# A pooling mixer's windowed means, moved from band matmuls to shifted adds on a transposed U

## What was changed

U is now computed transposed, with the weights stationary and 512 tokens moving, as the other chunks are. ScalarE adds the bias and writes it as fp32 into a buffer that has 16 columns of the preceding tokens in front. VectorE builds the window sums by log2(w) shifted adds (1, 2, 3 and 4 for windows 2, 4, 8 and 16), corrects the first 16 tokens of a sequence by a small table, and forms mean minus token in one more operation. The band matrices, their two start-up loads and the band matmuls with their copies from PSUM are gone.

```diff
-    ptm_d = dram("ptm", [128, 8 * 128])
-    ptf_d = dram("ptf", [128, 4 * 128])
+    corr_d = dram("corr", [128, 64])
...
-    UC, _ = A.new([1024], BF16)
+    UCY, _ = A.new([8, 16], F32)
+    CORR, _ = A.new([4, 16], F32)
...
-    U4, _ = A.new([4, 1024], BF16)
+    UB, _ = A.new([4, 528], F32)
...
-    dma("sp", FT[:, 0:2, :].rearrange("p a b -> p (a b)"), ptm_d, "c_ptm")
-    cp(PTM.rearrange("p a b -> p (a b)"), FT[:, 0:2, :].rearrange("p a b -> p (a b)"))
-    dma("sp", F(2), ptf_d, "c_ptf")
-    cp(PTF[:, 0, :, :].rearrange("p a b -> p (a b)"), F(2))
-    tt(PTF[:, 1, :, :].rearrange("p a b -> p (a b)"), F(2), PTF[:, 0, :, :].rearrange("p a b -> p (a b)"), ALU.subtract)
+    dma("sp", CORR.rearrange("p a b -> p (a b)"), corr_d, "c_corr")
...
         def pool_u(pg):
-            for hh in range(2):
-                W = wload(("wA", l, CH_U + 2 * pg + hh))
-                cb = pg * 256 + hh * 128
-                bank = hh
-                for i in range(i_k, GT):
-                    pairs = [(Xg[dc][:, i * 128:(i + 1) * 128], W[:, dc, :]) for dc in range(DC)]
-                    pairs.append((R1, ROWB[:, 128 + cb:128 + cb + 128]))
-                    mm(PS(bank)[:, i * 128:(i + 1) * 128], pairs)
-                cp(U4[:, i_k:, cb:cb + 128], PS(bank)[:, ck:].rearrange("p (a b) -> p a b", a=GT - i_k), eng="act")
+            w = POOL_WINDOWS[pg]
+            nsteps = {2: 1, 4: 2, 8: 3, 16: 4}[w]
+            for cc in range(2):
+                cu = 2 * pg + cc
+                bank = cu % 2
+                hchunk(CH_U + cu, bank, ck)
+                ua = UB[:, ubs["n"] % 2, :]
+                ubs["n"] += 1
+                tb = [UB[:, 2, :], UB[:, 3, :]]
+                act(ua[:, 16 + ck:], PS(bank)[:, ck:], AF.Identity, bias=col(74 + cu))
+                if g >= 1:
+                    cp(ua[:, 0:16], UCY[:, cu, :], eng="dve")
+                else:
+                    memset(ua[:, 0:16], 0.0)
+                if g < NG - 1:
+                    if g == 0:
+                        ts(UCY[:, cu, :], ua[:, 512:528], FLAG[:, 0:1], ALU.mult)
+                    else:
+                        cp(UCY[:, cu, :], ua[:, 512:528], eng="dve")
+                if carry_only:
+                    continue
+                lo = 0 if g >= 1 else 16 + ck
+                src = ua
+                sh = 1
+                for st_ in range(nsteps):
+                    dst = tb[st_ % 2]
+                    lo2 = lo + sh
+                    tt(dst[:, lo2:], src[:, lo2:], src[:, lo2 - sh:528 - sh], ALU.add)
+                    src, lo, sh = dst, lo2, sh * 2
+                if g == 1:
+                    tt(src[:, 16:32], src[:, 16:32], CORR[:, pg, :], ALU.mult)
+                stt(c(DF[:, pg % 2, cc, :]), src[:, 16 + cf:], 1.0 / w, ua[:, 16 + cf:], ALU.mult, ALU.subtract)
 
         def pool_mix(pg):
-            for cc in range(2):
-                cb = pg * 256 + cc * 128
-                dbank = 2 + cc
-                for i in range(i_f, GT):
-                    pairs = []
-                    if not (g == 0 and i == 0):
-                        prev = UC[:, cb:cb + 128] if i == 0 else U4[:, i - 1, cb:cb + 128]
-                        pairs.append((prev, PTM[:, pg, :]))
-                    cur = U4[:, i, cb:cb + 128]
-                    if g == 1 and i == 0:
-                        pairs.append((cur, PTF[:, 0, pg, :]))
-                        pairs.append((cur, PTF[:, 1, pg, :]))
-                    else:
-                        pairs.append((cur, PTM[:, 4 + pg, :]))
-                    mm(PS(dbank)[:, i * 128:(i + 1) * 128], pairs)
-                cp(c(DF[:, pg % 2, cc, :]), c(PS(dbank)), eng="dve")
             s_ = small["wp"] % 2
...
             if g == 0:
                 ts(VP[:, 0, :, :], VP[:, 4, :, :], FLAG[:, 0:1], ALU.mult)
-                ts(UC, U4[:, 3, :], FLAG[:, 0:1], ALU.mult)
             else:
                 cp(VP[:, 0, :, :], VP[:, 4, :, :], eng="dve")
-                cp(UC, U4[:, 3, :], eng="dve")
```

More of the change, by code:

```diff
@@ L30 @@
 LN_EPS = 1e-5
-NCOL = 74
+NCOL = 82
 NA = 35
@@ L269, in build_program @@
     R1, _ = A.new([128], BF16)
-    PTM, _ = A.new([8, 128], BF16)
-    PTF, _ = A.new([2, 4, 128], BF16)
     ONES, _ = A.new([128], BF16)
@@ L585, in layer_group @@
             drain(2)
+        ubs = {"n": 0}
         def pool_u(pg):
-            for hh in range(2):
-                W = wload(("wA", l, CH_U + 2 * pg + hh))
-                cb = pg * 256 + hh * 128
-                bank = hh
-                for i in range(i_k, GT):
-                    pairs = [(Xg[dc][:, i * 128:(i + 1) * 128], W[:, dc, :]) for dc in range(DC)]
-                    pairs.append((R1, ROWB[:, 128 + cb:128 + cb + 128]))
-                    mm(PS(bank)[:, i * 128:(i + 1) * 128], pairs)
-                cp(U4[:, i_k:, cb:cb + 128], PS(bank)[:, ck:].rearrange("p (a b) -> p a b", a=GT - i_k), eng="act")
@@ L776, in _const_tables @@
         ptf[:, pg, :] = (np.where((j <= t) & (j >= t - w + 1), 1.0 / cnt, 0.0) - (j == t)).astype(np.float32)
-    return bucket, mask.reshape(128, 512), ptm.reshape(128, 1024), ptf.reshape(128, 512)
+    corr = np.ones((4, 16), np.float64)
+    for pg, w in enumerate(POOL_WINDOWS):
+        tt_ = np.arange(16)
+        corr[pg] = w / np.minimum(tt_ + 1, w)
+    corr_first = np.broadcast_to(corr.reshape(1, 64), (128, 64)).astype(np.float32).copy()
+    return bucket, mask.reshape(128, 512), corr_first
 def _layer_weights(inp, l):
@@ L821, in _layer_weights @@
         cols[:, 58 + dch] = np.asarray(inp["ln_bias"][l], np.float32)[128 * dch + p]
+    for j in range(8):
+        cols[:, 74 + j] = b_in[2304 + 128 * j + p]
     rows = np.concatenate([b_in[1152:1280], b_in[2304:3328]]).astype(np.float32)
@@ L841, in _run_layers @@
     nc = _get_prog(nl)
-    bucket, mask01, ptm, ptf_first = _const_tables()
+    bucket, mask01, corr_first = _const_tables()
     rel_bias = np.asarray(inp["rel_bias"], np.float32)
@@ L851, in _run_layers @@
     biasT = biasT.reshape(8, 128, 512)
-    ptf_std = ptm.reshape(128, 8, 128)[:, 4:8, :].reshape(128, 512)
+    corr_std = np.ones((128, 64), np.float32)
     lw = [_layer_weights(inp, l) for l in layers]
@@ L881, in _run_layers @@
             "cols": np.ascontiguousarray(cols), "rows": rows,
-            "biasT": biasT, "mask01": mask01, "ptm": ptm,
-            "ptf": ptf_first if first else ptf_std,
+            "biasT": biasT, "mask01": mask01,
+            "corr": corr_first if first else corr_std,
             "flag": np.full((128, 8), 0.0 if first else 1.0, np.float32),
```

## The program it belongs to

```python
def multiscale_pool(u, w_pool, pool_scale):
    # POOL_WINDOWS = (2, 4, 8, 16): trailing mean over w positions, minus the token
    ug = u.reshape(B, S, 4, 256).astype(jnp.float32)
    cs = jnp.cumsum(ug, axis=1)
    for g, w in enumerate(POOL_WINDOWS):
        c = cs[:, :, g]
        lagged = jnp.pad(c[:, :S - w], ((0, 0), (w, 0), (0, 0)))
        count = jnp.minimum(t + 1, w).astype(jnp.float32)[None, :, None]
        means.append((c - lagged) / count)
    diff = (jnp.stack(means, axis=2) - ug).astype(u.dtype)
    mixed = jnp.einsum('bsgc,gcd->bsgd', diff, w_pool)
    return mixed.reshape(B, S, 1024) * pool_scale

h = jnp.einsum('bsd,dc->bsc', x, w_in) + b_in      # 2048 -> 4352 columns
q, k, v, g_attn, u_pool, g_pool = jnp.split(h, SPLIT_POINTS, axis=-1)
b = multiscale_pool(u_pool, w_pool, pool_scale) * jax.nn.silu(g_pool)
```

## The kernel as it stood

| what | value |
| --- | --- |
| time, median of 2 runs | 3479.57 us (3473.35 to 3485.8) |
| the profiled execution's own time | 3467.69 us |
| its span, slowest of 8 cores | 3466.1 us (cores 3450.6 to 3466.1) |
| TensorE matmul busy | 2913.3 us (84%), 22138 matmuls |
| VectorE busy | 1453.8 us (42%) |
| ScalarE busy | 1119.6 us (32%) |
| bytes moved by DMA | 440.56 MB, mean 127 GB/s |
| chain that ended last | PE 66%, DMA 18%, ACT 7%, issue 5%, DVE 4% |

### One profiled run, no edit

The page is one execution under the profiler, slowest core; times in us unless marked ns, Lnnn a source line. Parts: engine busy times, 40 slices in busy tenths (PEclk is TensorE's granted clock), DMA queues, the critical chain, the costliest instruction groups (busy, mean ns, idle before and its releaser), DMA issues.

```text
span 3466.1 us, 59368 instructions; the slowest of 8 cores (3450.6 to 3466.1 us)
## 1 busy us (share of the span) xinstructions
PE 2913.3 (84%) x22138; PEld 1743.2 (50%) x22138; DVE 1453.8 (42%) x2133; ACT 1119.6 (32%) x1983; POOL 522.2 (15%) x987
## 2 busy tenths in 40 slices
PE   3878889989987688998898557899889888998895
PEld 2644464446456455544644545554464446445642
DVE  2522552554255235235525512523552535245426
ACT  2521441253134135224412412522441234124313
POOL 0111112101211210210121121021012111210120
PEclk9989999999999999999999757999999989999997
DMA  7789659856988975885598898488658865876684
GB/s 154 146 152 151 110 94 134 133 94 110 140 134 137 159 131 84 135 139 98 99 144 138 148 163 136 77 142 138 105 92 142 140 115 91 136 133 129 127 145 109
DMA packets 156328, 440.56 MB, mean 127 GB/s; under 512 B 17424, under 2 KB 48656, under 8 KB 156048
## 3 DMA queue, kind: packets, MB, share of 16 engines
q0 software_dynamic: 142512, 412.42, 73.9%
q1 hardware_dynamic: 13536, 24.34, 2.2%
HBM read 840.67 MB, written 8.39 MB: 245 GB/s over the span
## 4 chain that ended last, share of the span: by engine, by line
PE 66%; DMA 18%; ACT 7%; issue 5%; DVE 4%; POOL 0%; ACTq 0%; DVEq 0%; SPq 0%; POOLq 0%
PE psum L322 62%; DMA arena<-wG 7%; ACT arena L335 6%; DMA arena<-wA 5%; DMA arena<-wO 3%; PE psum L526 3%; DMA arena<-xT 2%; DVE arena L339 2%; DVE arena L358 1%; PE psum L675 1%; PE psum L673 1%; DMA arena<-biasT 1%; DVE arena L368 1%; ACT arena L363 1%; POOL arena L310 0%
## 5 line engine op out<-in xcount | busy, mean ns | idle before, releaser
L322 PE MATMUL psum<-arena 128*128 128x128 bf16 (+3 forms) x20266 | 2743.3, 296 | 473.7 <-ACT arena L335 238.7
L322 PEld LDWEIGHTS psum<-arena 128*128 128x128 bf16 x20266 | 1607.1, 101 | 1549.2 <-issue 591.8
L335 ACT ACTIVATE arena<-arena 128x512 f32<-128x512 f32 (+8 forms) x900 | 516.6, 602 | 625.6 <-DVE arena L358 458.1
L358 DVE SCALAR_TENSOR_TENSOR arena<-arena,psum 128x512 f32<-128x512 f32 (+3 forms) x352 | 216.2, 615 | 915.3 <-ACT arena L335 583.1
L339 DVE TENSOR_TENSOR arena<-arena 128x512 f32<-128x512 f32 (+10 forms) x930 | 552.5, 615 | 93.0 <-ACT arena L335 51.9
L335 ACT ACTIVATE arena<-psum 128x512 bf16<-128x512 f32 (+4 forms) x480 | 267.4, 575 | 893.0 <-PE psum L322 607.9
L310 POOL DMA_DIRECT2D arena<-wA x396 | 210.1, 531 | 1767.4 <-PE psum L322 1351.1
L335 ACT ACTIVATE arena<-psum,arena 128x512 f32<-128x512 f32 (+8 forms) x464 | 290.4, 626 | 540.7 <-PE psum L322 409.4
L358 DVE SCALAR_TENSOR_TENSOR arena<-arena 128x512 f32<-128x512 f32 (+4 forms) x360 | 223.4, 620 | 552.9 <-ACT arena L335 515.5
L368 DVE RECIPROCAL arena<-arena 128x512 f32<-128x512 f32 (+3 forms) x88 | 256.7, 2917 | 72.6 <-ACT arena L335 72.6
L526 PE MATMUL psum<-arena 128*128 128x128 bf16 (+1 forms) x1520 | 178.3, 259 | 16.2 <-ACT arena L335 14.4
(11 more groups left out here) (14 smaller groups left out, 96.0 us busy)
## 6 DMA issues: line engine op xcount, KB each, us to landing
arena<-wA POOLq DMA_DIRECT2D x396, 512.0 KB, 6.1
arena<-wG POOLq DMA_DIRECT2D x176, 512.0 KB, 6.9
arena<-wO POOLq DMA_DIRECT2D x176, 512.0 KB, 6.1
arena<-xT SPq DMA_DIRECT2D x48, 256.0 KB, 5.0
arena<-wE POOLq DMA_DIRECT2D x176, 64.0 KB, 4.1
outT<-arena SPq DMA_DIRECT2D x32, 256.0 KB, 2.1
arena<-wP POOLq DMA_DIRECT2D x44, 128.0 KB, 6.7
arena<-pT POOLq DMA_DIRECT2D x11, 256.0 KB, 7.2
```

Source lines behind the costliest of these rows:

```text
L322: inst = e.matmul(out, lhsT=lhsT, rhs=rhs, start=(i == 0), stop=(i == n - 1))
L335: S_.add(eng, lambda e: e.activation(out=out, in_=in_, func=func, scale=scale, **kw), reads=rd, writes=[out])
L358: S_.add(eng, lambda e: e.scalar_tensor_tensor(out=out, in0=in0, scalar=scalar, in1=in1, op0=op0, op1=op1), reads=rd, writes=[out])
```

## Measured

Faster: a run takes 2.0% less time than it did.

| what | before | after |
| --- | --- | --- |
| ratio of the times, 95% interval | 1 | 0.980 (0.977 to 0.984) |
| time, median | 3479.57 us | 3415.21 us |
| span of the profiled execution, median of 8 cores | 3458.3 us | 3404.5 us |
| matmuls | 22138 | 17322 |
| VectorE busy, slowest core | 1453.8 us | 1618.4 us |

The account below looks back on a forecast made before the run. The prediction held that TensorE sets the pace where the change acts; 84 us from full groups, minus 16 for weights, plus 4 from narrower groups and 5 at the start, gave 77 us, about 3402 us, between 3370 and 3442.

Parts of the forecast that it names:

- the gain of a full group: Each of eight full groups: some 10 to 11 us less TensorE time, 84 us in all, minus 2 us each for weights.
- TensorE sets the pace of the stage: Pool stage: TensorE paces it, one middle step taking 17.20 us, 16.42 us of it for 188 matmuls.
- The gain from the third U chunk on: Full group's pool stage: 3.0 us less in each of three middle steps, about 1 us each from two further places.
- A middle step: Pool stage, three times a group: 17.20 us becomes 68 wide matmuls, about 14.2 us, 3.0 us less.
- the second pair of U chunks: Full group's pool stage: the second pair of U chunks gives about 1 us.
- The first pair of U chunks: Pool stage: gives nothing, as the matmuls behind it already waited 1.39 us for ScalarE and will only wait longer.
- Late weights: Pool steps: 2.23 MB in 14.2 us, 157 GB/s, is what full queues reach; 2 us off per full group, 16 us.
- VectorE's longer chain: Pool stage: up to five operations of 0.69 us more per chunk; worst step some 11 of 14.2 us, off the path.
- The rival in the prediction: Pool steps: VectorE's sums and ScalarE's queue make TensorE wait 4 us more per step, ending near 3520 us; slower given 0.03.
- The three narrower groups of the halo: Three groups narrower than the full ones: already bound by their loads, giving some 4 us together.
- The start: Start of the kernel: the table load of 4.27 us on the chain and its cast go, 5 us.

## Looking back

### What the prediction had right, and what it sized wrongly

**The main cause.** The kernel works through eight full groups of 512 tokens. The change made the pool stage of each, from the last attention gate chunk to the last pool gate chunk, 6.56 us shorter (79.65 to 73.09 us; a chunk is the matmuls of 128 output columns), and moved nothing else: the attention, embedding-gate and output-projection stages agree within 0.13 us. Most of it is the band matmuls and the wait in front of them: leaving these out of the kernel before, with U as it was, took 5.65 us off the stage. Computing U wide, with the band matmuls kept, took off 1.62 us. Of the 5.65 us, 2.63 us were a wait for another channel group's copy, which a different layout of U, tried on the kernel before, removed by itself.

The prediction was 3402 us, 77 us less and 2.2% faster. Measured were 3415 us and a ratio of 0.980 (0.977 to 0.984): 64 us less by the medians, about 60 against the larger number of runs of the kernel before, 54 between the traces. Whether the gain is over 2%, to which the prediction gave 0.58, that interval leaves open. The mechanism and the direction held. The step that failed is the gain of a full group: 8.5 us net were forecast (10.5 of work, less 2 for weights), 6.56 us were measured, nearly all of the difference in the term for work; and two smaller terms gave nothing. Term by term:

- **TensorE sets the pace of the stage, and the gain is its removed work: right.** Work and the waits that hung on it, 9.4 us per group, went: 0.35 us in each of eight U chunks (3.80 to 3.45 us), 1.87 us in three of the gate chunks behind band matmuls (5.32 to 3.45 us) and 0.95 us in the fourth.
- **The gain from the third U chunk on, put at 10 to 11 us per group and summed as 10.5: too large by about 1.8 us.** This is the term that failed most. The first two chunks aside, 9.4 - 0.7 = 8.7 us went. Two errors are in the forecast. It priced a wide matmul at 0.208 us, from 48 in a 10 us window, but such a count takes in the matmuls that the window's edges cut; the distance of chunk ends gives 3.45 / 16 = 0.2156 us. A middle step of 68 then takes 14.66 us in place of 14.2, which makes 1.4 us over three steps. And the second pair of U chunks belongs to the first of these three steps and was added once more, 1 us. That 11 was rounded down to 10.5 gave 0.5 us back, by luck.
- **The first pair of U chunks gives nothing, since TensorE waits for ScalarE behind it: right in the sum, short in the cause.** The first two chunks gained 0.7 us; the third, which should have gained 0.35 us, went from a mean of 4.15 to 4.66 us, so 0.86 us came back there. The wait for ScalarE did grow, because ScalarE, busy with the end of the attention and the layer norm that was put off, begins to read the first U chunk 19.2 us into the stage before and 19.3 us after. And in 14 of the 64 groups in the trace the granted clock behind that wait fell to 0.50, which was not foreseen. With U on four PSUM banks in place of two the wait went, no third chunk ran slow, and the stage fell by another 1.59 us.
- **Late weights, put at 2 us per group: right, though the size was an allowance and not worked out.** TensorE's waits for weights rose from 0.08 to 1.08 us; with four loads fewer in a group they fell to 0.04 us and the stage by 1.76 us.
- **VectorE's longer chain stays off the path: right.** Without its 20 adds the stage took 72.96 us in place of 73.09 us. The rival in the prediction, that VectorE and ScalarE hold TensorE by 4 us a step, is ruled out for VectorE; ScalarE holds it mainly at the third U chunk.
- **The three narrower groups of the halo, held to be bound by their loads, give 4 us together: wrong.** Their pool stages, and that of the group that only carries state, changed by +1.5, -1.4, -0.8 and +0.2 us (difference of the medians over eight cores), no gain beyond their scatter.
- **The start gives 5 us, as a table load and its cast go: wrong.** The table load of 4.27 us left the chain, and others grew. In the first chain of the kernel after, the loads of the attention's bias tables follow directly:

```profile
44.16 4.96 DMA arena<-biasT
...
62.12 11.06 DMA arena<-biasT
```

  The first attention matmul moved from 80.5 to 78.9 us (medians of eight cores), and the end of the first attention stage stayed, 148.3 and 148.5 us.

So 8 x 6.56 = 52.5 us stand where the sum had 68 (84 for work, less 16 for weights), and nothing that rises above the scatter where it had 9.

### What to carry to other kernels

Price a matmul by the distance of two events that each close a chunk, not by a count in a window, whose edges cut matmuls on both sides. Before a stage is rewritten, ask of each wait in it whether the waiting instruction reads what it waits for: here a new layout of one buffer gave 2.6 us by itself, where the whole change gave 6.6. When a stage is made shorter on the pacing engine, look at once at its entry and its loads, because the work ahead of it and the weights keep their times: 2.8 of the 9.4 us came back, and in trials by themselves one more pair of PSUM banks took 1.6 us off the stage and four loads fewer 1.8 us.

### What the runs showed of the hardware that was not expected

A wait of 2.27 us at the third U chunk of the faster stage was followed by windows with a granted clock of 0.50 and 0.70, the first of these with 6 matmuls in 2 us where later ones have 11; a wait of 2.35 us in the middle of the stage by 0.62 over 4 us. Seventeen chunks took 7.3 to 7.9 us in place of 3.45 us in this way, behind waits of 2.0 to 2.6 us; five waits of 1.4 to 2.2 us left the clock at 1.00, so a wait of about 2 us sometimes costs its own length and sometimes, with the slow stretch behind it, nearly twice that. The Trainium skill describes such drops under "TensorE: Matmul & The Clock Gate", "HAM oscillation — how this bites in real kernels", behind waits for DMA. Two of the 17 here fit that; one came behind a wait for VectorE, and 14 behind a wait for a PSUM bank that ScalarE had not yet read, all of which went with two more banks.
